# A mixture-of-experts layer: the down product as four slabs of 256 features, with all weights split and in one ring

## What was changed

Gate, up and down weights come as one series of pieces through one ring of seven 1 MB places. Every piece, down's too, is split by ScalarE and VectorE into one of three slots, two pieces ahead of TensorE. The hidden values of an expert are kept whole (22 tiles, both parts). After an expert's 22 pieces of gate and up, the down product is done slab by slab: 256 output features at a time over all 22 hidden tiles, in pieces of 8, 8 and 6 tiles. The rows of a down load are thus 256 floats where they were 1024. Gate, up and the slabs share four banks of PSUM, the transposes have four of their own. X, the expert's input, has one buffer where it had two.

```diff
-        RING = 4
-        raw = sb("rawW", [P, RING, 3, NK * W_STEP])
-        wd_ = io["w_down"][0].rearrange("e (s f p) d -> p e s f d", p=P, f=2)
+        RING, SLOTS = 7, 3
+        UNIT = NK * W_STEP
+        FT = FF // P
+        SLABS, PIECES = D // W_STEP, [(0, 8), (8, 16), (16, FT)]
+        UE = 2 * STEPS + SLABS * len(PIECES)
+        NU = E * UE
+        raw = sb("rawW", [P, RING, UNIT])
+        wS = [sb(f"wS_{x}", [P, SLOTS, UNIT], F32R) for x in ("hi", "lo")]
+        wd_ = io["w_down"][0].rearrange("e (t p) d -> p e t d", p=P)
+        def load(sp, n):
+            kind, e, i, piece = unit(n)
+            dst = raw[:, n % RING, :].rearrange("p (k f) -> p k f", f=W_STEP)
+            if kind == "D":
+                a, b = PIECES[piece]
+                dst, src = dst[:, 0:b - a, :], wd_[:, e, a:b, i * W_STEP:(i + 1) * W_STEP]
             else:
+                src = (wg_ if kind == "G" else wu_)[:, e, :, i * W_STEP:(i + 1) * W_STEP]
+            sp.dma_start(dst, src).then_inc(f_raw[n % RING], 16)
+        def split_hi(act, n):
+            act.wait_ge(f_raw[n % RING], 16 * (n // RING + 1))
+            if n >= SLOTS:
+                act.wait_ge(f_pe, n - SLOTS + 1)
             for half in range(2):
+                at = half_of(n, half)
+                act.activation(wS[0][:, n % SLOTS, at], raw[:, n % RING, at], ACT.Copy).then_inc(f_hi, 1)
+        def split_lo(dve, n):
             for half in range(2):
+                at = half_of(n, half)
+                dve.wait_ge(f_hi, 2 * n + half + 1)
+                dve.tensor_tensor(wS[1][:, n % SLOTS, at], raw[:, n % RING, at], wS[0][:, n % SLOTS, at].bitcast(F32),
+                                  ALU.subtract).then_inc(f_lo, 1)
...
-            X = sb("X", [P, 2, NK, 2 * C], F32R, c)
-            hid = sb("hid", [P, 2, 2 * C], F32, c)
-            psG, psU = ps("psG", [P, 2, 512], c), ps("psU", [P, 2, 512], c)
-            psY = ps("psY", [P, 3, 512], c)
-            psT = ps("psT", [P, 512], c)
+            X = sb("X", [P, NK, 2 * C], F32R, c)
+            hid = sb("hid", [P, FT, 2 * C], F32R, c)
+            psA = ps("psA", [P, 4, 512], c)
+            psT = [ps(f"psT{i}", [P, 512], c) for i in range(4)]
...
                 def _(sp):
-                    for s in range(RING, NS):
-                        sp.wait_ge(f_lo[G_], 2 * (s - RING + 1))
-                        load(sp, G_, s)
-                        sp.wait_ge(f_lo[U_], 2 * (s - RING + 1))
-                        load(sp, U_, s)
-                        sp.wait_ge(f_d, s - RING + 1)
-                        load(sp, D_, s)
+                    for n in range(RING, NU):
+                        sp.wait_ge(f_lo, 2 * (n - RING + 1))
+                        load(sp, n)
...
+                    def pair(out, n, at, x, first, last):
+                        pe.matmul(out[:, 0:2 * C], wS[0][:, n % SLOTS, at], x, start=first, stop=False,
+                                  skip_group_check=True)
+                        return pe.matmul(out[:, 0:C], wS[1][:, n % SLOTS, at], x[:, 0:C], start=False, stop=last,
+                                         skip_group_check=True)
-                    def down(s):
-                        e, i = divmod(s, STEPS)
-                        pe.wait_ge(f_raw[D_][s % RING], 16 * (s // RING + 1))
-                        pe.wait_ge(f_h, s + 1)
-                        if i == 0 and e:
-                            pe.wait_ge(f_y, e)
-                        w = raw[:, s % RING, D_, :]
-                        for f in range(2):
-                            for d in range(NK):
-                                mm = pe.matmul(psY[:, d // 3, d % 3 * C:(d % 3 + 1) * C],
-                                               w[:, f * D + d * P:f * D + (d + 1) * P], hid[:, s % 2, f * C:(f + 1) * C],
-                                               start=(i == 0 and f == 0 and d % 3 == 0),
-                                               stop=(i == STEPS - 1 and f == 1), skip_group_check=True)
-                        mm.then_inc(f_d, 1)
+                    def down(n, e, q, piece):
+                        if piece == 0:
+                            if q < 2:
+                                pe.wait_ge((f_ga, f_ua)[q], STEPS * (e + 1))
+                            else:
+                                pe.wait_ge(f_y, SLABS * e + q - 1)
+                        a, b = PIECES[piece]
+                        if q == 0:
+                            pe.wait_ge(f_h, STEPS * e + b // 2)
+                        for t in range(a, b):
+                            if t == a or 2 * (t - a) == b - a:
+                                pe.wait_ge(f_lo, 2 * n + (1 if t == a else 2))
+                            for d in range(2):
+                                at = slice((t - a) * W_STEP + d * P, (t - a) * W_STEP + (d + 1) * P)
+                                mm = pair(psA[:, q % 2 * 2 + d, :], n, at, hid[:, t, :], t == 0, t == FT - 1)
+                        mm.then_inc(f_pe, 1)
...
+                    for n in range(NU + 1):            # ScalarE
+                        if n:
+                            low_part(n - 1)
+                        if n + 2 < NU:
+                            split_hi(act, n + 2)
+                        if n:
+                            finish(n - 1)
+                            e, u = divmod(n - 1, UE)
+                            if u == 2 * STEPS and e + 1 < E:
+                                x_hi(e + 1)
...
+                    for n in range(NU + 1):            # VectorE
+                        if n:
+                            join(n - 1)
+                        if n + 2 < NU:
+                            split_lo(dve, n + 2)
+                        if n:
+                            hidden_lo(n - 1)
+                            e, u = divmod(n - 1, UE)
+                            if u == 2 * STEPS and e + 1 < E:
+                                x_lo(e + 1)
```

More of the change, by code:

```diff
@@ L1169, in build @@
+        f_raw = [sem(f"f_raw{j}") for j in range(RING)]
+        f_hi, f_lo, f_pe = sem("f_hi"), sem("f_lo"), sem("f_pe")
         wg_ = io["w_gate"][0].rearrange("e (k p) f -> p e k f", p=P)
         wu_ = io["w_up"][0].rearrange("e (k p) f -> p e k f", p=P)
-        wd_ = io["w_down"][0].rearrange("e (s f p) d -> p e s f d", p=P, f=2)
-        def load(sp, kind, s):
-            e, i = divmod(s, STEPS)
-            dst = raw[:, s % RING, kind, :]
-            if kind == D_:
-                dst, src = dst.rearrange("p (f d) -> p f d", f=2), wd_[:, e, i, :, :]
-            else:
-                dst, src = dst.rearrange("p (k f) -> p k f", k=NK), (wg_, wu_)[kind][:, e, :, i * W_STEP:(i + 1) * W_STEP]
-            sp.dma_start(dst, src).then_inc(f_raw[kind][s % RING], 16)
@@ L1195, in split_hi, with half_of @@
+        def half_of(n, half):
+            kind, e, i, piece = unit(n)
+            size = UNIT if kind != "D" else (PIECES[piece][1] - PIECES[piece][0]) * W_STEP
+            return slice(half * size // 2, (half + 1) * size // 2)
+        def split_hi(act, n):
+            act.wait_ge(f_raw[n % RING], 16 * (n // RING + 1))
+            if n >= SLOTS:
+                act.wait_ge(f_pe, n - SLOTS + 1)
             for half in range(2):
-                dst, src = half_of(kind, s, half, 0)
-                act.activation(dst, src, ACT.Copy).then_inc(f_hi[kind], 1)
@@ L1229, in _ @@
                     act.activation(L[:], L[:], ACT.Exp).then_inc(e_exp, 1)
-                    for kind in (G_, U_):
-                        split_hi(act, kind, 0)
+                    for n in range(2):
+                        split_hi(act, n)
                 @block.tensor
@@ L1292, in _ @@
                     op.then_inc(e_t, 1)
-                    for kind in (G_, U_):
-                        split_lo(dve, kind, 0)
+                    for n in range(2):
+                        split_lo(dve, n)
                 @block.sync
                 def _(sp):
-                    for s in range(RING):
-                        for kind in (G_, U_, D_):
-                            load(sp, kind, s)
+                    for n in range(RING):
+                        load(sp, n)
         with ExitStack() as c:
-            X = sb("X", [P, 2, NK, 2 * C], F32R, c)
+            X = sb("X", [P, NK, 2 * C], F32R, c)
             xm, xmP = sb("xm", [P, NK, CS], F32, c), sb("xmP", [P, NK, P], F32, c)
-            gl, ul = sb("gl", [P, 2, C], F32, c), sb("ul", [P, 2, C], F32, c)
-            ga, ua = sb("ga", [P, 2, C], F32, c), sb("ua", [P, 2, C], F32, c)
-            sg = sb("sg", [P, 2 * C], F32, c)
-            hid = sb("hid", [P, 2, 2 * C], F32, c)
+            gl, ul, yl = sb("gl", [P, 2, C], F32, c), sb("ul", [P, 2, C], F32, c), sb("yl", [P, 2, C], F32, c)
+            ga, ua, ya = sb("ga", [P, 2, C], F32, c), sb("ua", [P, 2, C], F32, c), sb("ya", [P, 2, C], F32, c)
+            sg = sb("sg", [P, 2, C], F32, c)
+            hf = sb("hf", [P, 2, C], F32, c)
```

(208 more changed lines are left out.)

89 lines of the change are left out of this document (19 added, 70 removed).

## What the kernel has to compute

```python
def ec_moe(h, w_router, w_gate, w_up, w_down):
    ...
    gates, idx = lax.top_k(aff.T, cap)
    xs = ht[idx]
    a = jnp.einsum('ecd,edf->ecf', xs, w_gate)
    u = jnp.einsum('ecd,edf->ecf', xs, w_up)
    y = jnp.einsum('ecf,efd->ecd', jax.nn.silu(a) * u, w_down) * gates[..., None].astype(h.dtype)
    out = jnp.zeros((t, d), h.dtype).at[idx.reshape(-1)].add(y.reshape(-1, d))
```

## Where the time went without the edit

| | |
|---|---|
| median time | 3201.77 us |
| the profiled execution | 3206.33 us, span 3204.4 us |
| TensorE busy | 3009.9 us, 94% |
| VectorE busy | 1480.1 us, 46% |
| ScalarE busy | 1173.1 us, 37% |
| mean granted TensorE clock | 0.966 |
| moved by DMA | 668.36 MB, mean 209 GB/s |

### One profiled run, no edit

How to read it: one execution, slowest core, us unless ns; L and a number is a source line. 1 busy time by engine, 2 the same in 40 slices (tenths; PEclk the granted TensorE clock), 3 DMA queues, 4 the chain that set the end, 5 groups by cost and what they waited for, 6 DMA issues and landing times. The chain is left out here.

```text
span 3204.4 us, 50989 instructions
## 1 busy us (share of the span) xinstructions
PE 3009.9 (94%) x21343; PEld 2870.6 (90%) x21343; DVE 1480.1 (46%) x2266; ACT 1173.1 (37%) x1895; POOL 315.6 (10%) x427
## 2 busy tenths in 40 slices
PE   8999998989189999999999999999999999999994
PEld 2699997768179999999999999999999999999994
DVE  1334332122545455555545555555555545554542
ACT  2222221133133443444434444444344434433442
POOL 1234332022000000000000000000000000000002
PEclk9899999989589999999999999999999999999997
DMA  8311102044547777777877877787787778877774
GB/s 319 126 39 31 37 26 67 31 165 147 191 144 250 260 259 250 258 258 248 261 252 260 263 245 258 253 268 246 255 266 254 250 250 267 258 244 257 253 231 146
DMA packets 483324, 668.36 MB, mean 209 GB/s; under 512 B 14689, under 2 KB 418993, under 8 KB 480050
## 3 DMA queue, kind: packets, MB, share of 16 engines
q1 hardware_dynamic: 476978, 644.45, 60.7%
q0 software_dynamic: 6144, 20.98, 2.7%
HBM read 633.39 MB, written 31.98 MB: 208 GB/s over the span
## 5 line engine op out<-in xcount | busy, mean ns | idle before, releaser
L1386 PE MATMUL psY<-hid,rawW 128*128 128x160 f32 x5632 | 799.9, 300 | 0.0
L1386 PEld LDWEIGHTS psY<-hid,rawW 128*128 128x128 f32 x5632 | 769.8, 190 | 0.0
L1372 PE MATMUL psG<-X,wG_hi 128*128 128x320 f32 x2816 | 756.2, 352 | 4.1 <-DVE X L1509 4.1
L1372 PE MATMUL psU<-X,wU_hi 128*128 128x320 f32 x2816 | 743.1, 347 | 0.0
L1373 PE MATMUL psG<-X,wG_lo 128*128 128x160 f32 x2816 | 667.1, 237 | 0.0
L1373 PE MATMUL psU<-X,wU_lo 128*128 128x160 f32 x2816 | 666.0, 236 | 0.0
L1373 PEld LDWEIGHTS psG<-X,wG_lo 128*128 128x128 f32 x2816 | 539.6, 192 | 0.0
L1373 PEld LDWEIGHTS psU<-X,wU_lo 128*128 128x128 f32 x2816 | 537.9, 191 | 0.0
L1372 PEld LDWEIGHTS psG<-X,wG_hi 128*128 128x128 f32 x2816 | 530.4, 188 | 4.5 <-DVE X L1509 4.5
L1372 PEld LDWEIGHTS psU<-X,wU_hi 128*128 128x128 f32 x2816 | 528.3, 188 | 0.0
L1539 DVE TENSOR_TENSOR ga<-psG,gl 128x320 f32<-128x320 f32 x176 | 86.6, 492 | 795.6 <-ACT gl L1469 795.6
(11 more groups left out here) (222 smaller groups left out, 2942.6 us busy)
## 6 DMA issues: line engine op xcount, KB each, us to landing
rawW<-in_w_gate SPq DMA_DIRECT2D x176, 1024.0 KB, 7.8
rawW<-in_w_up SPq DMA_DIRECT2D x176, 1024.0 KB, 11.0
rawW<-in_w_down SPq DMA_DIRECT2D x176, 1024.0 KB, 5.0
wm<-in_w_mod SPq DMA_DIRECT2D x24, 1024.0 KB, 5.1
raw<-in_w_in SPq DMA_DIRECT2D x32, 192.0 KB, 2.4
rawc<-catT SPq DMA_DIRECT2D x10, 512.0 KB, 5.9
acc<-x SPq DMA_DIRECT2D x10, 512.0 KB, 2.7
xn<-xn SPq DMA_DIRECT2D x10, 512.0 KB, 4.1
```

The costliest lines, as they stand in the source:

```text
L1372: pe.matmul(out[:, f, 0:2 * C], hi, x, start=(k == 0), stop=False, skip_group_check=True)
L1386: mm = pe.matmul(psY[:, d // 3, d % 3 * C:(d % 3 + 1) * C], w[:, f * D + d * P:f * D + (d + 1) * P], hid[:, s % 2, f * C:(f + 1) * C], sta ...
```

## Expected

The prediction took TensorE to bound the kernel where the change acts; 36 us from the down product and 2 us at the end gave 3201.8 - 38 = 3164 us, range 3148 to 3186.

## Timing with the edit

The kernel now needs 1.4% less time.

The kernel after takes 3158.05 us (median of 4 runs, 3157.57 to 3160.01) against 3201.85 us for the kernel before on the same chip: 43.8 us less, ratio 0.986 with a 95% interval of 0.9843 to 0.9877. The forecast was 3164 us with a range of 3148 to 3186.

What follows compares the result with a forecast made beforehand.

Steps and rivals of the forecast that it cites:

- TensorE as the bound: In the experts' steady stretch, TensorE is busy in all 142 us at granted clock 1.00, so matrix work sets the gain.
- The size of the gain in the experts: Down product in the experts: split pairs replace plain float32 matmuls, taken as 36 us saved.
- the length of the down bursts: Down matmuls of a step: 4.39 us becomes 4.13 us, saving 0.26 us a step, 46 us over 176 steps.
- the length of a step: Step of 256 hidden features, 12.76 us, less gate, up and transposes leaves down nearer 4.3 us: gain about 32 us.
- The part outside the matrix stretch: At the kernel's end, 2 us saved, as the last slab is a quarter of the old result.
- The added work: Per expert, splitting 11 MB more plus joining and splitting hidden values and slabs: DVE some 112 of 137 us, ACT 91.
- The strongest way to the other side: Weight loads held to some 235 GB/s, an expert takes 147 us, kernel about 3310 us; chance of slower 0.07.

## Afterwards

### Why the prediction was right

**The main cause.** The kernel is 43.8 us faster because TensorE, which sets the pace of the experts from end to end, needs less time for the down product: two split matmuls (hi on 320 columns, lo on 160) take 0.258 us where a plain float32 product of 160 columns takes 0.272. With slabs, one ring, splits and banks all kept and the plain product alone put back, the kernel took 3196.75 us where the changed kernel takes 3158.05: 38.7 of the 43.8 us, uncertain by some 2 us. By the distances between starts it is (0.2718 - 0.258) x 2816 tiles, 39 us, and the experts' stretch of the traces got 39.6 us shorter.

**TensorE as the bound** held. It was said to be busy throughout and to remain so; after the change it is busy in all 137.6 us of a steady stretch at granted clock 1.00.

**The size of the gain in the experts** was said to be 36 us, between 46 from the length of the down bursts and 32 from the length of a step. It is 39.6. The burst's 0.137 us a matmul was slightly long: over bursts of 88 the distance is 0.136 us. That 36 was taken, below the middle of the two readings, had no row behind it. Both distances were read from the trace and not explained; the right size so rests on a good reading, not on knowing why a pair costs 0.258 us.

**The part outside the matrix stretch was mis-sized.** The sum gave it 2 us, at the end, where the last slab is a quarter of the old result. By the two profiled executions it is 6.9 us: 2.7 at the end, near what was said, and 4.2 ahead of the first expert, which the prediction left out. The term missed is that four transposes no longer share one bank of PSUM with the copies that empty it: from the first transpose to the first matmul of the experts it took 13.0 us, now 9.1. With one bank for the transposes in the changed kernel it took 13.2 us again, and the whole kernel 3165.16 us, 7.1 us more; the rest of that is a wait of 2.4 us in the last expert and a stretch at a lower granted clock behind it. With 36 and 2 us in place of 39.6 and 6.9 the forecast of 3164 us is 8.5 us short of the gain of the two profiled executions, and 6 us above the measured median.

**The added work was off the path,** as said. DVE was expected at 112 of 137 us and has 105.6 of 137.6, ACT at 91 and has 85.4. With all of that work still done, the kernel with the plain down product has an experts' stretch of 2254.6 us, against 2255.1 before the change: the splitting, the slabs, the smaller ring and the single X cost nothing there.

**The strongest way to the other side,** loads held back by 1 KB rows and a smaller ring at some 3310 us, did not happen. The queue of weight loads takes 78.8% of the engines' time for 34.56 MB in 137.6 us, against 74.1% for 34.61 MB in 142 us. As share times time this is 108.4 us against 105.2, 3% more for the same bytes, which came out of idle time.

**Why the gain is not larger.** A float32 matmul of 160 columns takes 0.136 us, which at 2.4 GHz is 2.04 cycles a column, and there are two per product: 640 columns' worth of cycles. A pair has 480, which at one cycle each would be 0.200 us, an estimate; the gain would then be near 200 us. It was not, since every matmul also needs a weight load, and no down product measured at 2.4 GHz averaged less than 0.111 us a matmul: with both matmuls of a pair on 160 columns the pair took 0.222 us and the kernel 3058.0 us, and a float32 matmul took the same 0.111 us on 64 columns. It is the loads that keep this distance and not the matmuls: inside a pair of 320 and 160 columns the next hi matmul starts 0.07 us after the lo one, while the loads there begin 0.11 and 0.15 us apart in turn. The Trainium skill, in "TensorE: Matmul & The Clock Gate", section "LDWEIGHTS (loading the stationary operand)", puts a load of P columns at P / 1.2 ns, 107 ns for 128; the distances of these runs at granted clock 1.00 agree within 4%. At granted clock 0.50 they do not: there pairs of 64 columns had starts 0.213 us apart, and the measurement decides. The Trainium skill, in "FP8 and Floating Point Precision", section "TensorE Precision Notes", counts four passes for true float32; two matmuls at two cycles a column agree with that.

The pair of 320 and 160 columns costs 0.036 us above the floor of two loads, and the kernel before shows why. It has split products of other widths ahead of the experts, each matmul with its own load, at granted clock 1.00:

```profile
560.16 0.28 PE L774 MATMUL up<-hT_lo,wf_hi 128*128 128x256 f32 x1
...
562.56 0.28 PE L774 MATMUL up<-hT_hi,wf_hi 128*128 128x256 f32 x1
```

```profile
750.20 0.39 PE L1038 MATMUL opsD<-wo_lo,cat_hi 128*128 128x512 f32 x1
...
754.73 0.39 PE L1038 MATMUL opsD<-wo_hi,cat_hi 128*128 128x512 f32 x1
```

Twenty starts lie between the rows of each: 0.120 us a matmul of 256 columns, 0.227 of 512, which is one cycle of 2.4 GHz for each further column. A matmul of 320 columns lies between them at an estimated 0.147 us. That and the 0.111 us of the lo matmul make 0.258 us, the pair as measured. So the wide matmul pays for its columns and the narrow one for its weight load. That the two costs simply add up is worked out from these rows; no run varied the width of the hi matmul alone other than to 160 columns.

### What to carry to other kernels

Price a change of matmul form by distances between starts and not by columns or busy time. Where each matmul has its own 128x128 float32 or float32r weights, take for each the larger of two costs and add them up: its load, 0.111 us here at 2.4 GHz, and its columns (float32r 0.120 us at 256 and 0.227 at 512, float32 0.136 at 160). By columns alone the step from a float32 product to a pair would have gained 0.072 us; it gained 0.014. Undoing one part, the plain product in the new order, tells a gain of the form from a gain of the order in a single run. And look at the ends of a stage: a few small jobs through one shared buffer were worth 7 us, 4 of them ahead of the first expert and 3 in the last one, though in the fifteen experts between such waits were hidden.

### What the runs showed of the hardware that was not expected

- A 128x128 float32 or float32r weight load paces TensorE at 0.111 us a matmul at 2.4 GHz, seen at 64 columns of float32 and at 160 of float32r; 128 columns of float32 took 0.113, 160 took 0.136. From the start of a hi matmul of 320 columns to that of the lo one of 160 it was about 0.19 us, from there to the next hi one 0.07. At a granted clock of 0.50 the distance was 0.213 us, with 64 columns of float32r.
- TensorE can be busy in 100% of a stretch and still be granted half the clock. With pairs of 64 columns in float32r the granted clock fell to 0.50 in the slabs, returned to 1.00 in gate and up (pairs of 320 and 160), and fell again in the slabs of other experts; the kernel took 3607.6 us, 550 us more than the one with pairs of 160 and 160. The float32 product on the same 64 columns, whose matmuls start 0.111 us apart, kept 1.00 and took 3057.6 us. So here the kernel that moved fewer columns per weight load was the slower one. Why the clock fell for the one form and not for the other stays open.
